# First four weight units as 512 columns by four feature tiles, x in eight pieces, and the third unit split ahead of the norm's squares

### What is the reference?

```
y = rmsnorm(h, norm_g[0, 0])
z = gelu(y @ w_in)                    # 1024 x 2048
u, v = z[..., :1024], z[..., 1024:]
v = layernorm(v, ln_g, ln_b)
v = einsum('gpq,bnqgc->bnpgc', masked w_s, v) + b_s
y = (u * v) @ w_out
```

### What was edited?

The host lays the first four units out anew: a unit now holds 512 output columns for four of the eight feature tiles, so that two units make one half of `v`, and TensorE's products for them are 512 columns wide instead of 256. x is loaded in eight pieces of 128 KB, one ahead of each of the eight weight pieces, instead of four of 256 KB among the first unit's pieces only. ScalarE and VectorE split one tile of x and one weight piece in turn, then split the third unit, and only then make the norm's squares and their sums, and after those split the fourth unit. TensorE makes the line and the means after three quarters of the third unit. The GELU of `v` runs on 512 columns, and after its first half ScalarE splits units 4 and 5.

```diff
@@ block.sync
             for u in range(PIECED):
                 for c in range(PIECES):
-                    if u == 0:
-                        sp_.dma_start(x_in[:, 2 * c:2 * c + 2, :], xT[:, 2 * c:2 * c + 2, :]).then_inc(x_landed[c], 16)
+                    k = PIECES * u + c
+                    sp_.dma_start(x_in[:, k, :], xT[:, k, :]).then_inc(x_landed[k], 16)
@@ block.tensor (in place of unit_token)
+            def unit_wide(u, ks):
+                f, half = divmod(u - U_GMLP, 2)
+                if u >= PIECED and ks[0] == 0:
+                    pe.wait_ge(lo_ready, u + 1)
+                wh = w_hi[:, u % HIGH, :].rearrange("p (k m) -> p k m", k=PIECES)
+                wl = w_lo[:, u % LOW, :].rearrange("p (k m) -> p k m", k=PIECES)
+                for c in ks:
+                    k = PIECES * half + c
+                    if u < PIECED:
+                        pe.wait_ge(alo_ready, k + 1)
+                        if c < PIECES - 1:
+                            pe.wait_ge(piece_lo, (PIECES - 1) * u + c + 1)
+                        else:
+                            pe.wait_ge(lo_ready, u + 1)
                     for n in range(2):
+                        t = slice(n * P, (n + 1) * P)
+                        mm = three(acc[:, 2 * f + n, :], a_hi[:, k, t], a_lo[:, k, t], wh[:, c, :], wl[:, c, :],
+                                   k == 0, k == DT - 1)
+                if ks[-1] == PIECES - 1:
+                    mm.then_inc(unit_done, 1)
...
-            for q in range(4):
-                unit_token(U_GMLP + q, q, after=J_START if q == 0 else None, res=acc)
-                if q == 1:
-                    line_by_position()
-                    start_mean()
+            unit_wide(U_GMLP, range(PIECES))
+            unit_wide(U_GMLP + 1, range(PIECES))
+            unit_wide(U_GMLP + 2, range(0, 3))
+            line_by_position()
+            start_mean()
+            unit_wide(U_GMLP + 2, range(3, PIECES))
+            unit_wide(U_GMLP + 3, range(PIECES))
@@ block.scalar
                 for j in range(DT):
-                    act.wait_ge(x_landed[j // 2], 16)
+                    act.wait_ge(x_landed[j], 16)
                     hi_of(a_hi[:, j, :], x_in[:, j, :], ahi_ready, scale=prm[:, g + j:g + j + 1])
-                    if j % 2:
-                        piece_hi_of(act, 0, j // 2)
-                for c in range(PIECES):
-                    piece_hi_of(act, 1, c)
+                    piece_hi_of(act, j // PIECES, j % PIECES)
+                split_hi(act, PIECED)
+                for c in range(NB):
                     act.activation(sq[:, c, :], x_b[:, c, :], ACT.Square).then_inc(x_squared, 1)
-                for u in early_splits(J_START):
-                    split_hi(act, u)
+                split_hi(act, PIECED + 1)
...
-            for q in range(4):
-                if 1 <= q < 3:
-                    split_hi(act, U_GMLP + q + CUT)
-                token_copy(U_GMLP + q, q, q, gv, ACT.Gelu_apprx_tanh, v_gelu, src=acc, scaled=True)
+            for f in range(2):
+                act.wait_ge(unit_done, U_GMLP + 2 * f + 2)
+                for n in range(2):
+                    act.activation(gv[:, n, feats(f)], acc[:, 2 * f + n, :], ACT.Gelu_apprx_tanh, scale=rs2[:, T + n:T + n + 1])\
+                       .then_inc(v_gelu, 1)
+                if f == 0:
+                    split_hi(act, U_GMLP + 1 + CUT)
+                    split_hi(act, U_GMLP + 2 + CUT)
@@ block.vector
-                    if j % 2:
-                        piece_lo_of(dve, 0, j // 2)
-                for c in range(PIECES):
-                    piece_lo_of(dve, 1, c)
+                    piece_lo_of(dve, j // PIECES, j % PIECES)
+                split_lo(dve, PIECED)
                 dve.wait_ge(x_squared, NB)
...
-                for u in early_splits(J_START):
-                    split_lo(dve, u)
-                    if u == 2:
-                        dve.wait_ge(line_made, 1)
-                        dve.tensor_copy(line, wk[0:8, 2, 0:REL]).then_inc(line_copied, 1)
+                split_lo(dve, PIECED + 1)
+                dve.wait_ge(line_made, 1)
+                dve.tensor_copy(line, wk[0:8, 2, 0:REL]).then_inc(line_copied, 1)
...
-                dve.wait_ge(v_gelu, 4 * half + 4)
+                dve.wait_ge(v_gelu, 2 * half + 2)
@@ host
+def wide_units(w):
+    t = w.reshape(2, DT // 2, P, 2, D // 2)
+    return np.ascontiguousarray(t.transpose(3, 0, 2, 1, 4)).reshape(-1, P, UNIT)
...
-    parts += [up_units(w[:, D:], straight(D)), up_units(w[:, :D], straight(D)), down_units(a["a_w_out"][0])]
+    parts += [wide_units(w[:, D:]), up_units(w[:, :D], straight(D)), down_units(a["a_w_out"][0])]
```

More of the change, by code:

```diff
@@ L224, in build @@
         hi_ready, lo_ready, unit_done = sem("hi_ready"), sem("lo_ready"), sem("unit_done")
-        x_landed = [sem(f"x_landed{b}") for b in range(NB)]
+        x_landed = [sem(f"x_landed{k}") for k in range(DT)]
         prm_landed, rest_landed = sem("prm_landed"), sem("rest_landed")
@@ L386, in by_threes @@
             return n != J_POOL
-        def a_ready(n, k):
-            return k + 1 if n == J_START else DT + 4 * n + 3 + k // 4
         def turn(n, h, f):
@@ L757, in token_part @@
                     mm.then_inc(unit_done, 1)
-            def unit_token(u, bank, after=None, hi=a_hi, lo=a_lo, res=wk):
-                if u >= PIECED:
+            def unit_wide(u, ks):
+                f, half = divmod(u - U_GMLP, 2)
+                if u >= PIECED and ks[0] == 0:
                     pe.wait_ge(lo_ready, u + 1)
[L763 to L768, removed]
+                wh = w_hi[:, u % HIGH, :].rearrange("p (k m) -> p k m", k=PIECES)
[6 more added lines that the diff above has]
+                            pe.wait_ge(piece_lo, (PIECES - 1) * u + c + 1)
                         else:
                             pe.wait_ge(lo_ready, u + 1)
-                    if after is not None:
-                        pe.wait_ge(alo_ready, a_ready(after, k))
                     for n in range(2):
[L774 to L777, removed]
+                        t = slice(n * P, (n + 1) * P)
[3 more added lines that the diff above has]
+                    mm.then_inc(unit_done, 1)
             def down_half(u, h, kk, f, k_hi, k_lo, res, first, last):
@@ L1341, in low_copy, with token_copy @@
                 act.activation(dst, banks[:, :, T:2 * T], ACT.Copy).then_inc(done, 1)
-            def token_copy(u, q, bank, dst, func, done, src=wk, scaled=False):
+            def token_copy(u, q, bank, dst, func, done, src=wk):
                 act.wait_ge(unit_done, u + 1)
                 for n in range(2):
-                    scale = rs2[:, T + n:T + n + 1] if scaled else 1.0
-                    act.activation(dst[:, n, q * T:(q + 1) * T], src[:, bank, n * T:(n + 1) * T], func, scale=scale)\
-                       .then_inc(done, 1)
+                    act.activation(dst[:, n, q * T:(q + 1) * T], src[:, bank, n * T:(n + 1) * T], func).then_inc(done, 1)
             act.wait_ge(eps_set, 1)
@@ L1591, in start @@
                 for j in range(DT):
-                    dve.wait_ge(x_landed[j // 2], 16)
+                    dve.wait_ge(x_landed[j], 16)
                     dve.wait_ge(ahi_ready, j + 1)
```

### What does the profiler show before the change?

How to read it: one execution, slowest core, us unless ns; L and a number is a source line. 1 busy time by engine, 2 the same in 40 slices (tenths; PEclk the granted TensorE clock), 3 DMA queues, 4 the chain that set the end, 5 groups by cost and what they waited for, 6 DMA issues and landing times.

```text
span 1085.8 us, 15706 instructions
## 1 busy us (share of the span) xinstructions
PE 1064.6 (98%) x6390; PEld 939.5 (87%) x6390; DVE 757.6 (70%) x895; ACT 633.8 (58%) x854; POOL 117.6 (11%) x115
## 2 busy tenths in 40 slices
PE   9999999999999999999998999999999999999997
PEld 8989888888999898888887888888899979888886
DVE  6878777667877788766768856556775658665654
ACT  6756666557566676665566435354577876443432
POOL 0000431220000004652100000000000000000000
PEclk9999999999999999999999999999999999999999
DMA  8935785564544446575541674555273334746451
GB/s 339 333 118 177 254 302 170 187 212 137 183 154 166 155 154 232 197 251 194 190 159 40 233 272 173 203 185 197 75 261 128 117 116 155 252 167 220 161 190 39
DMA packets 31142, 202.21 MB, mean 186 GB/s; under 512 B 3640, under 2 KB 3808, under 8 KB 8544
## 3 DMA queue, kind: packets, MB, share of 16 engines
q1 hardware_dynamic: 28032, 189.16, 49.3%
q0 software_dynamic: 3040, 12.07, 3.4%
HBM read 200.15 MB, written 2.63 MB: 187 GB/s over the span
## 4 chain that ended last, share of the span: by engine, by line
PE 82%; DVE 10%; ACT 4%; issue 2%; DMA 1%; POOL 1%; SPq 0%; DVEq 0%; ACTq 0%; POOLq 0%
PE wk L658 20%; PE wk L688 12%; PE acc L634 9%; PE acc L635 9%; PE acc L636 9%; PE wk L634 5%; PE wk L636 5%; PE wk L635 5%; DVE w_lo L319 3%; PE wk L679 1%; DVE region L1846 1%; PE acc L829 1%; DVE x L1636 1%; PE acc L679 1%; PE acc L1122 1%
## 5 line engine op out<-in xcount | busy, mean ns | idle before, releaser
L319 DVE TENSOR_TENSOR w_lo<-raw,w_hi 128x2048 fp32r<-128x2048 f32 x162 | 370.1, 2291 | 54.8 <-ACT w_hi L298 49.5
L298 ACT ACTIVATE w_hi<-raw 128x2048 fp32r<-128x2048 f32 x168 | 320.0, 1908 | 15.7 <-DMA raw<-ws 13.1
L658 PE MATMUL wk<-a_hl,w_hi 128*128 128x512 f32 x1024 | 245.5, 392 | 4.6 <-DVE region L1983 2.7
L658 PEld LDWEIGHTS wk<-a_hl,w_hi 128*128 128x128 f32 x1024 | 191.7, 189 | 44.5 <-DVE region L1983 2.9
L634 PE MATMUL acc<-w_hi,b_hl 128*128 128x512 f32 x432 | 168.9, 391 | 0.0
L635 PE MATMUL acc<-w_lo,b_hl 128*128 128x512 f32 x432 | 168.6, 390 | 0.0
L636 PE MATMUL acc<-w_hi,b_hl 128*128 128x512 f32 x432 | 168.1, 389 | 0.0
L688 PEld LDWEIGHTS wk<-a_hl,w_lo 128*128 128x128 f32 x1216 | 155.1, 191 | 5.1
L688 PE MATMUL wk<-a_hl,w_lo 128*128 128x256 f32 x1216 | 158.0, 283 | 0.0
L1521 ACT ACTIVATE region<-wk 128x512 f32<-128x512 f32 x30 | 17.9, 598 | 155.5 <-PE wk L688 155.5
L636 PEld LDWEIGHTS acc<-w_hi,b_hl 128*128 128x128 f32 x432 | 81.1, 188 | 17.2
(11 more groups left out here) (257 smaller groups left out, 1588.0 us busy)
## 6 DMA issues: line engine op xcount, KB each, us to landing
raw<-ws SPq DMA_DIRECT2D x173, 1024.0 KB, 4.9
gain<-gains POOLq DMA_DIRECT2D x13, 512.0 KB, 5.1
raw<-ws SPq DMA_DIRECT2D x8, 256.0 KB, 6.6
region<-rows SPq DMA_DIRECT2D x1, 1664.0 KB, 9.4
lines_dram<-line_dram POOLq DMA_DIRECT2D x1, 1536.0 KB, 7.9
bias<-gains POOLq DMA_DIRECT2D x3, 512.0 KB, 5.1
region<-xT SPq DMA_DIRECT2D x4, 256.0 KB, 4.9
x<-x_rows SPq DMA_DIRECT2D x1, 1024.0 KB, 7.1
```

What stands on the lines that cost most here:

```text
L298: act.activation(w_hi[:, u % HIGH, :], raw[:, u % RAW, :], ACT.Copy).then_inc(hi_ready, 1)
L319: dve.tensor_tensor(low_of(u), raw[:, u % RAW, :], w_hi[:, u % HIGH, :].bitcast(F32), ALU.subtract).then_inc(lo_ready, 1)
L658: pe.matmul(banks[:, m, :], wh[:, k, m * P:(m + 1) * P], a_hl[:, k, :, :].rearrange("p e t -> p (e t)"), start=k == 0, stop=False, skip_gr ...
```

### How fast was the old version?

| what | value |
|---|---|
| time, median of 3 runs | 1088.11 us (1085.56 to 1089.3) |
| the profiled execution | 1088.06 us, span 1085.8 us, TensorE clock granted 0.997 |
| TensorE busy | 1064.6 us, 98% of the span |
| VectorE, ScalarE, GpSimd busy | 757.6, 633.8, 117.6 us |
| DMA | 202.21 MB, mean 186 GB/s |
| chain of waits | TensorE 82%, VectorE 10%, ScalarE 4% |

### What did the forecast say?

TensorE, continuous from first products to fifth unit, was taken as the bound unless a split came late; fifth unit at 35.8 us against 33.34 us sums to 2.5 us lost, 2.2 us taken: 1090.3 us, range 1086.5 to 1092.8 us.

### Did it help?

Run time stayed within half a per cent, up by 0.20%.

The changed kernel takes 1090.24 us (median of 20 runs, 1088.33 to 1092.43) against 1088.16 us for the kernel before in the same rounds: a ratio of 1.0020, 95% interval 1.0013 to 1.0026, so 2.1 us or 0.2% slower. The profiled execution of the changed kernel took 1090.94 us with a span of 1089.1 us (before: 1088.06 and 1085.8 us).

The account below looks back on a forecast made before the run.

Parts of the forecast that it names:

- Wide products: TensorE, first four units: 24 512-column products take 5.45 us a unit against 5.76 us for 48 256-column ones, 1.25 us gained.
- The third unit's landing decides: Wait before the third unit: its split and VectorE part end near 20.7 us; TensorE idles 3 us from 17.7 us.
- The same bytes lie ahead of it: Third unit's transfer: the same bytes are ahead of it as before, when ScalarE found it landed at 16.41 us.
- The strongest rival: Third unit lands 1.5 us later from x in eight pieces and the earlier fourth-unit request: 1092.0 us; chance of slower 0.29.
- Line and means end near 26.4 us: TensorE, third unit: 18 products of 4.1 us, then line and mean of 1.6 us, end there against 22 us before.
- 4.0 us from the square root's table load to the first GELU: ScalarE behind the means: the 4.0 us needed before is kept, putting the GELU at 30.4 us.
- part of a rival: Faster rival: table load ahead of the mean's wait, third unit landed by 15 us, 1086.5 us; chance of faster 0.11.
- the 35.8 us of the sum: Fifth unit's forecast start, after GELUs, split and VectorE part, against 33.34 us before: a loss of 2.5 us.
- From the GELU to the fifth unit 5.4 us: ScalarE and VectorE: two 512-column GELUs of 1.3 us, a split of 1.9 us and a VectorE part of 2.2 us.
- TensorE itself would be ready near 33.2 us: Before the fifth unit: TensorE's own work would be done then, while the unit's split comes at 35.8 us.
- 2.2 us instead of 2.5 us: Whole kernel: 2.2 us of the 2.5 us loss is taken, because the third unit could land a little earlier.
- Passed on whole: Behind the fifth unit: TensorE is continuous there, so the summed loss of 2.5 us reaches the end.

### Why was the prediction right, and which terms were off?

The prediction said 1090.3 us, a loss of about 2.2 us; measured were 1090.24 us and a loss of 2.1 us (ratio 1.0020, 1.0013 to 1.0026). The main cause is the reordering. The squares now come behind the third unit's split, and TensorE's two small products of 1.6 us together, the line and the means, behind three quarters of the third unit. So they no longer fill TensorE's wait for the third unit, and the means, and with them the square root, the GELU and the split of the fifth unit (the first weight unit behind `v`) that stands behind it, come later. With the reordering alone undone, and the 512-column units and the eight pieces of x kept, the kernel took 1087.94 us, ratio to the kernel before 1.0000 (0.9991 to 1.0009), and its fifth unit started at 32.79 us instead of 36.70 us.

In the traces the way from 33.34 us (fifth unit before) to 36.70 us (after) splits into three parts, by an estimate from the runs with 24 small products of no use in TensorE's wait for the third unit, whose clock stayed full. The third unit started at 21.28 us in the changed kernel; where it started a little earlier or later, the fifth unit is moved by as much. With the small products and the fifth unit's split ahead of the square root the fifth unit started at 33.92 us (third at 21.03 us): 0.8 us for the wait on the third unit, net of what the wide products give. With the small products alone it started at 35.23 us (third at 21.35 us): 1.0 us for the late split of the fifth unit. The last 1.5 us are the clock, granted at half from about 21 to 24.4 us.

Point by point:

- *Wide products: 5.45 us a unit instead of 5.76 us, 1.25 us in all.* Right in size: 0.227 us each in the changed kernel (fifteen products between 14.97 and 18.37 us). The first product starts at 6.96 us instead of 7.25 us, where 0.4 us was said. Of this the end sees little: with the order undone the fifth unit starts 0.55 us earlier than before, and a time of that size is within the interval.
- *The third unit's landing decides, so putting the squares behind its split gains almost nothing.* Right. TensorE idled 2.5 us where 3 us was said; both ends of the wait came later than forecast, 18.8 us instead of 17.7 us and 21.28 us instead of 20.7 us. ScalarE found the unit landed at 16.99 us (16.41 us before, 16.7 to 17.2 us in the other runs with eight pieces). "The same bytes lie ahead of it" left out that its transfer is asked for later, at 9.09 us instead of 7.76 us. Whether that makes the half microsecond, or x in 1 KB rows, or the fourth unit asked for at 11.6 us instead of 12.7 us, wasn't tried. The strongest rival, a third unit 1.5 us later, had the direction right and more than twice the size.
- *Line and means end near 26.4 us.* Too early by 2.3 us: they end near 28.7 us. Of this 0.6 us is the later start of the third unit, and 1.7 us is a missing term, the clock. After 2.5 us of idle time it was granted at half, and the third unit's first three pieces took 5.8 us instead of 4.1 us. With the small products in the wait they took 4.3 us.
- *4.0 us from the square root's table load to the first GELU.* Mis-sized the other way. The table was loaded at 22.80 us, while ScalarE was waiting for the means; from the square root (28.93 us) to the GELU (31.24 us) it was 2.3 us. The prediction named this as part of a rival, together with a third unit that lands by 15 us, which didn't come, and didn't price it into its sum. The two errors nearly cancel, by luck, and the fifth unit at 36.70 us lies 0.9 us behind the 35.8 us of the sum.
- *From the GELU to the fifth unit 5.4 us* (two GELUs, one split, its low part): 36.70 - 31.24 = 5.46 us. Right.
- *TensorE itself would be ready near 33.2 us, so all of the loss is the late fifth unit.* Wrong as a division of the loss. TensorE's own work lasted until about 35.7 us, and it waited 0.87 us for the fifth unit. The late split alone is about 1.0 us. With only that split moved ahead the kernel took 1088.13 us (1.0003, 0.9993 to 1.0013), which looks as if it were all; but in that run's profile the clock stayed full too.
- *2.2 us instead of 2.5 us, because the third unit could land a little earlier.* It landed 0.6 us later, so the reason was wrong.
- *Passed on whole.* Right in the trace: the next norm's first square starts 3.45 us later (77.09 against 73.64 us), as much as the fifth unit's start.

So the direction and the path, through the late means to the late fifth unit, were right, and that the number came out within 0.1 us is partly luck.

The traces show 3.4 us while the medians differ by 2.1 us; when the changed kernel was run again they differed by 2.9 us (1090.38 against 1087.46 us, ratio 1.0019, 1.0007 to 1.0030). The clock's share of the median is open. It fell in both profiles of the changed kernel, but not behind the same wait when the fifth unit's split was moved ahead (2.47 us of idle time, granted clock 1.00). The mean granted clocks of the single runs don't settle it. Of the 20 timed runs of the changed kernel nine show 0.995 or 0.996, with a mean time of 1091.0 us, and eleven 0.997 or 0.998, with 1089.5 us. But of 52 runs of the kernel before, whose trace has no such wait, the seven at 0.996 took 1090.1 us on the mean and the other 45 took 1087.4 us, so a lower mean clock goes with a longer time there as well. With the small products in the wait the kernel took 1089.0 us (1.0008, 0.9997 to 1.0019), whose interval overlaps that of the changed kernel, so the timings alone don't prove the clock's part.

The page "TensorE: Matmul & The Clock Gate" of the Trainium skill (Part 1, "What's actually happening": the table of the two states and the remarks under it) says that an idle array goes to 1.2 GHz and that how many slow products a kernel sees at its start depends on the run. The traces agree with the first: behind the wait the granted clock was 0.50, which is 1.2 GHz, from 22 to 24 us in both profiles of the changed kernel. For the second they show seven products at half rate in each of these two profiles, and none behind an equal wait with the fifth unit's split moved ahead.

### What carries over to other kernels?

A small piece of work that fills an engine's wait for a transfer costs nothing there; before moving it, look at what ended that wait, and at what hangs on the result. Moving a split ahead of other work gains nothing where the DMA lands the data last. A wait on TensorE has two prices, its own length and, sometimes, a stretch at half the clock behind it: count the second one into the range.

### What was not expected of the hardware?

The granted clock fell to half after an idle time of 2.5 us, in two profiles of three with such a wait, and came back some 3 us after TensorE resumed (21.28 to 24.43 us). With twenty-four 256-column bf16 products in the wait (2.79 us) it stayed full, in two profiles of two; as it also stayed full once without them, that they held it isn't proven. The table load that belongs to the square root ran ahead of the semaphore wait written in front of the square root: it started at 22.80 us, the square root at 28.93 us.
